# Three stage openings of a hybrid mixer and expert layer: W_in loaded by columns, state-space coefficients moved, first expert weights loaded in the planning stage

**Profiler page.** The page is one execution under the profiler, slowest core; times in us unless marked ns, Lnnn a source line. Parts: engine busy times, 40 slices in busy tenths (PEclk is TensorE's granted clock), DMA queues, the critical chain, the costliest instruction groups (busy, mean ns, idle before and its releaser), DMA issues. The chain is left out here.

```text
span 3932.4 us, 66218 instructions
## 1 busy us (share of the span) xinstructions
PE 3682.6 (94%) x19155; PEld 3048.6 (78%) x19156; DVE 2293.3 (58%) x4783; ACT 1213.2 (31%) x2704; POOL 1538.5 (39%) x1253
## 2 busy tenths in 40 slices
PE   5999999999999497999994999999999999999998
PEld 4888888888888386888883778888788888888886
DVE  4666666666565684566668645452636466453674
ACT  4333333333333242222222222323232232233332
POOL 1222222323232100000001656665667677666553
PEclk9999999999999698999995999999999999999999
DMA  3000010000010103333333756664656677554664
GB/s 126 31 23 32 21 32 21 32 21 32 21 32 16 66 27 124 129 128 133 128 116 121 239 170 193 183 212 122 199 151 204 179 219 225 177 176 140 193 202 112
DMA packets 174472, 463.03 MB, mean 118 GB/s; under 512 B 17920, under 2 KB 29124, under 8 KB 173896
## 3 DMA queue, kind: packets, MB, share of 16 engines
q1 hardware_dynamic: 144024, 362.77, 27.2%
q0 software_dynamic: 30400, 99.68, 10.6%
HBM read 341.25 MB, written 121.67 MB: 118 GB/s over the span
## 5 line engine op out<-in xcount | busy, mean ns | idle before, releaser
L2102 DVE CAST w_hi<-w_raw 128x2048 fp32r<-128x2048 f32 x192 | 297.8, 1551 | 661.2 <-ACTq L2250 346.6
L2306 PE MATMUL e_bank<-w_hi,e_xT_hi 128*128 x1520 | 615.5, 405 | 44.5 <-DVE w_lo L2104 22.7
L2308 PE MATMUL e_bank<-w_hi,e_xT_lo 128*128 x1520 | 603.8, 397 | 0.0
L2307 PE MATMUL e_bank<-w_lo,e_xT_hi 128*128 x1520 | 603.4, 397 | 0.0
L754 PE MATMUL a_bank<-a_w_hi,a_xT_hi 128*128 128x512 f32 (+1 forms) x1280 | 498.3, 389 | 36.9 <-DVE a_xT_lo L545 36.9
L2104 DVE TENSOR_TENSOR w_lo<-w_raw,w_hi 128x2048 fp32r<-128x2048 f32 x192 | 512.0, 2666 | 6.6
L756 PE MATMUL a_bank<-a_w_hi,a_xT_lo 128*128 128x512 f32 (+1 forms) x1280 | 483.8, 378 | 0.0
L755 PE MATMUL a_bank<-a_w_lo,a_xT_hi 128*128 128x512 f32 (+1 forms) x1280 | 480.9, 376 | 0.0
L2306 PEld LDWEIGHTS e_bank<-w_hi,e_xT_hi 128*128 128x128 f32 x1520 | 288.6, 190 | 121.5 <-issue 58.8
L2166 POOL DMA_INDIRECT x_dram<-ys,icol x95 | 248.4, 2614 | 266.5 <-ACTq L2253 252.9
L2308 PEld LDWEIGHTS e_bank<-w_hi,e_xT_lo 128*128 128x128 f32 x1520 | 288.0, 189 | 68.3
(11 more groups left out here) (408 smaller groups left out, 6814.4 us busy)
## 6 DMA issues: line engine op xcount, KB each, us to landing
w_raw<-in_w_gate SPq DMA_DIRECT2D x64, 1024.0 KB, 5.6
w_raw<-in_w_up SPq DMA_DIRECT2D x64, 1024.0 KB, 6.2
w_raw<-in_w_down SPq DMA_DIRECT2D x64, 1024.0 KB, 5.6
a_x<-in_x SPq DMA_DIRECT2D x32, 512.0 KB
m_x<-in_x SPq DMA_DIRECT2D x32, 512.0 KB, 4.7
x_dram<-m_x SPq DMA_DIRECT2D x32, 512.0 KB, 2.6
xn_dram<-m_xn SPq DMA_DIRECT2D x32, 512.0 KB, 2.9
w_raw<-x_dram SPq DMA_DIRECT2D x32, 512.0 KB, 5.3
```

What stands on the lines that cost most here:

```text
L2102: V.tensor_copy(w_hi[:, part, :], raw[r][:]).then_inc(w_hi_ready, 1)
L2306: nc.tensor.matmul(out[:], lhs_hi[:, k, :], hi, start=k == 0, stop=False)
L2307: nc.tensor.matmul(out[:], lhs_hi[:, k, :], lo, start=False, stop=False)
L2308: ins = nc.tensor.matmul(out[:], lhs_lo[:, k, :], hi, start=False, stop=k == blocks - 1)
```

**Old kernel.**

| quantity | value |
|---|---|
| time, median of 3 runs | 3936.08 us (3935.4 to 3938.45) |
| the profiled execution's own time | 3935.1 us |
| its span in the trace | 3932.4 us |
| TensorE matmul busy | 3682.6 us, 94% |
| VectorE, ScalarE, GpSimd busy | 58%, 31%, 39% |
| mean granted TensorE clock | 0.967 |
| DMA engines' mean busy share, 0 to 46 us | 0.79, at 254 GB/s |
| TensorE busy, 0 to 46 us | 1.97 us |
| TensorE busy, 1320 to 1369 us (state space opens) | 1.44 us |
| TensorE busy, 2119 to 2143 us (experts open) | 1.94 us |

**Computes.**

```python
h = rmsnorm(x, norm_mix_g)
z = h @ w_in                      # 1024 x 2312
aq, ak, av, su, cq, ck, cv, ci, cf, co, gu, gv = split(z)
y_a = sliding_window_sink_attention(aq, ak, av, sinks)
y_b = s5_mixer(su, ...)           # dt = exp(log_dt); a_bar = exp((a_re + i a_im) * dt)
                                  # b_bar = (a_bar - 1) / a * b; scan over the sequence
y_c = mlstm_mixer(cq, ck, cv, ci, cf, co, ...)
y_d = sgu_mixer(gu, gv, ...)
x = x + concat[y_a, y_b, y_c, y_d] @ w_out
h = rmsnorm(x, norm_ffn_g)
x = x + hier_moe(h)               # 32 experts, 1024 x 512 gate and up, 512 x 1024 down
return rmsnorm(x, norm_final_g)
```

**Change tried.** Three openings are altered.

1. W_in is loaded in 40 pieces, column block by column block (four of 512 columns, one of 264). The staging buffers are now `mix`, `ge`, `wT`, `cv` and `qk`, so `z` is free, and TensorE projects a column block of tile 0 once its eight pieces are split. Tile 0's evictions are interleaved with the splits.
2. The loads, the two exponentials and the angle of the state space move into the last tiles of the first stage, ahead of the tails of tiles 28, 29 and 30 on VectorE. Within the state-space stage the coefficients of the first quad come before the level powers, and the `oo` half has a semaphore of its own.
3. The first three halves of expert 0's weights are loaded at the start of the planning stage, into raw buffers kept from there on; and GpSimd's first subtraction for tile 0 comes ahead of the gather for tile 1.

```diff
+def exponential(V, chain, s5, out, x):
...
+def angle(V, chain, s5):
...
-def project_and_mix(nc, io, u_dram, mix_dram):
+def project_and_mix(nc, io, u_dram, mix_dram, s5):
...
-        QUARTER = ZW // 4
-        pieces = [(k, h * QUARTER) for k in range(KD) for h in range(4)]
-        staging = [z[:, h * QUARTER:(h + 1) * QUARTER] for h in range(4)] + [mix[:, 0:QUARTER]]
-        assert QUARTER <= 3 * GW
+        pieces = [(k, c, w) for c, w in ZCHUNKS for k in range(KD)]
+        flat = lambda a: a[:].rearrange("p h n -> p (h n)")
+        staging = [mix[:, 0:ZCHUNK], ge[:], flat(wT), flat(cv), flat(qk)]
...
             load_x(1)
+            for name in ("ldt", "are", "aim", "sign"):
+                sp.dma_start(s5[name][:], io[name]).then_inc(s5_in, 16)
...
-                act.wait_ge(weights_in, ALL_IN)
-                evac_xT(0)
+                    if n == KD - 1:
+                        act.wait_ge(weights_in, ALL_IN)
+                        evac_xT(0)
+                    elif k == KD - 1 and c >= ZCHUNKS[2][0]:
+                        evac_z(0, n // KD - 2)
                 act.wait_ge(xn_ready, 3)
                 square(1)
+                evac_z(0, 3)
                 act.wait_ge(w_lo_ready, len(pieces))
-                for n in range(len(ZCHUNKS)):
-                    evac_z(0, n)
+                evac_z(0, 4)
...
+            s5_steps = Chain(dve, s5_chain)
             for t in range(TILES - 4, TILES - 1):
+                if t == TILES - 4:
+                    dve.wait_ge(s5_in, 16 * 4)
+                    exponential(nc.vector, s5_steps, s5, s5["dt"][:], s5["ldt"][:])
+                elif t == TILES - 3:
+                    s5_steps(nc.vector.tensor_tensor(s5["mag"][:], s5["are"][:], s5["dt"][:], ALU.mult))
+                    exponential(nc.vector, s5_steps, s5, s5["mag"][:], s5["mag"][:])
+                else:
+                    angle(nc.vector, s5_steps, s5)
                 tail(t, n)
...
                 transpose_x(0)
-                pe.wait_ge(w_lo_ready, len(pieces))
+                for n in range(len(ZCHUNKS)):
+                    pe.wait_ge(w_lo_ready, KD * (n + 1))
+                    project(0, n)
                 pe.wait_ge(sgu_masked, 1)
-                for n in range(len(ZCHUNKS)):
-                    project(0, n)
                 transpose_x(1)
...
             dve.sem_inc(powers_ready, 1)
...
+            def coefficients(i):
+                o, z = oo[i % 2][:], zz[i % 2][:, :, 0:L, :]
+                chain(V.tensor_tensor(z, over_steps(bb1, i), over_channels(rr, i), ALU.mult))
+                chain(V.tensor_tensor(term[:], over_steps(bb2, i), over_channels(ri, i), ALU.mult))
+                chain(V.tensor_tensor(z, z, term[:], ALU.add))
+                dve.sem_inc(coeffs, 1)
...
+                chain(V.tensor_tensor(o, o, term[:], ALU.add))
+                dve.sem_inc(outs_ready, 1)
+
+            dve.wait_ge(reversed_ready, 2 * L)
+            coefficients(0)
             chain(V.tensor_copy(qr[:, 0, :], pr[:, L, :]))
             chain(V.tensor_copy(qi[:, 0, :], pi[:, L, :]))
             for n in range(1, LEVELS):
...
+                if e == 0:
+                    pe.wait_ge(outs_ready, i + 1)
                 nc.tensor.matmul(B1[:, P:2 * P], zz[j][:, e, L // 2:L, :],
...
+            for m, half in ((0, 0), (0, 1), (1, 0)):
+                load_weights(sp, io, raw, raw_in, 0, m, half)
             sp.dma_start(x2_dram[SEQ:SEQ + P, :], io["x"][0:P, :]).then_inc(trash_out, 16)
...
+            for m, half in ((1, 1), (2, 0), (2, 1)):
+                load_raw(0, m, half)
+            with sp.Fori(1, NE) as e:
+                for m in range(3):
                     for half in range(2):
...
             def prologue():
                 gather(0, 0)
+                split_x(0, 0)
                 gather(1, 1)
-                split_x(0, 0)
```

More of the change, by code:

```diff
@@ L111, in bc, with round_to_int @@
     return ap.unsqueeze(2).to_broadcast([ap.shape[0], ap.shape[1], n])
-def project_and_mix(nc, io, u_dram, mix_dram):
+def round_to_int(V, chain, out, x):
+    chain(V.tensor_scalar(out, x, 12582912.0, None, ALU.add))
+    chain(V.tensor_scalar(out, out, 12582912.0, None, ALU.subtract))
+def exponential(V, chain, s5, out, x):
+    ex, en, en2, ei, ep, es = (s5[n] for n in ("ex", "en", "en2", "ei", "ep", "es"))
+    chain(V.tensor_scalar(ex[:], x, -104.0, 89.0, ALU.max, ALU.min))
+    chain(V.tensor_scalar(en[:], ex[:], 1.4426950408889634, None, ALU.mult))
+    round_to_int(V, chain, en[:], en[:])
+    chain(V.scalar_tensor_tensor(ex[:], en[:], -0.693359375, ex[:], ALU.mult, ALU.add))
+    chain(V.scalar_tensor_tensor(ex[:], en[:], 2.12194440e-4, ex[:], ALU.mult, ALU.add))
+    chain(V.tensor_scalar(ep[:], ex[:], 1.0 / 40320, None, ALU.mult))
+    for c in (5040, 720, 120, 24, 6, 2, 1):
+        chain(V.scalar_tensor_tensor(ep[:], ep[:], 1.0 / c, ex[:], ALU.add, ALU.mult))
+    chain(V.tensor_scalar(ep[:], ep[:], 1.0, None, ALU.add))
+    chain(V.tensor_scalar(en2[:], en[:], 0.5, None, ALU.mult))
+    round_to_int(V, chain, en2[:], en2[:])
+    chain(V.tensor_tensor(en[:], en[:], en2[:], ALU.subtract))
+    for n in (en, en2):
+        chain(V.tensor_scalar(es[:], n[:], 127.0, 8388608.0, ALU.add, ALU.mult))
+        chain(V.tensor_copy(ei[:], es[:]))
+        chain(V.tensor_tensor(ep[:], ep[:], ei[:].bitcast(F32), ALU.mult))
+    chain(V.tensor_copy(out, ep[:]))
+def angle(V, chain, s5):
+    en, th = s5["en"], s5["th"]
+    chain(V.tensor_tensor(th[:], s5["aim"][:], s5["dt"][:], ALU.mult))
+    chain(V.tensor_scalar(en[:], th[:], 0.15915494309189535, None, ALU.mult))
+    round_to_int(V, chain, en[:], en[:])
+    chain(V.scalar_tensor_tensor(th[:], en[:], -6.28125, th[:], ALU.mult, ALU.add))
+    chain(V.scalar_tensor_tensor(th[:], en[:], -0.0019340515136718750, th[:], ALU.mult, ALU.add))
+    chain(V.scalar_tensor_tensor(th[:], en[:], -1.2556659146e-06, th[:], ALU.mult, ALU.add))
+    chain(V.tensor_scalar(th[:], th[:], 3.1415925, -3.1415925, ALU.min, ALU.max))
+def project_and_mix(nc, io, u_dram, mix_dram, s5):
     semaphores = []
@@ L273, in project_and_mix @@
         pool_mix_chain = sem("a_pool_mix_chain")
+        s5_in, s5_chain = sem("s5_in"), sem("s5_chain")
         LOADS = [(ident, io["ident"]), (gate_b, io["gate_b"]),
@@ L321, in _ @@
             load_x(0)
-            for n, (k, c) in enumerate(pieces):
+            for n, (k, c, w) in enumerate(pieces):
                 if n == len(staging):
@@ L505, in prologue @@
                 square(0)
-                for n, (k, c) in enumerate(pieces):
+                for n, (k, c, w) in enumerate(pieces):
                     act.wait_ge(piece_in[n % len(staging)], 16 * (n // len(staging) + 1))
-                    nc.scalar.activation(w_hi[:, k, c:c + QUARTER], staging[n % len(staging)], ACT.Copy,
+                    nc.scalar.activation(w_hi[:, k, c:c + w], staging[n % len(staging)][:, 0:w], ACT.Copy,
                                          scale=g_mix[:, k:k + 1]).then_inc(w_hi_ready, 1)
-                act.wait_ge(weights_in, ALL_IN)
-                evac_xT(0)
+                    if n == KD - 1:
[3 more added lines that the diff above has]
+                        evac_z(0, n // KD - 2)
                 act.wait_ge(xn_ready, 3)
                 square(1)
+                evac_z(0, 3)
                 act.wait_ge(w_lo_ready, len(pieces))
-                for n in range(len(ZCHUNKS)):
-                    evac_z(0, n)
+                evac_z(0, 4)
             run_slots(act, slot, prologue)
@@ L530, in _ @@
             dve.wait_ge(gain_in, 16)
[L532 to L539, removed]
             def evac_xT(t):
@@ L719, in tail @@
                                         bc(hrs[:], DH), ALU.mult).then_inc(mix_ready, 1)
-            evac_xT(0)
+            for n, (k, c, w) in enumerate(pieces):
+                dve.wait_ge(w_hi_ready, n + 1)
+                nc.vector.scalar_tensor_tensor(w_lo[:, k, c:c + w], staging[n % len(staging)][:, 0:w], g_mix[:, k:k + 1],
+                                               w_hi[:, k, c:c + w], ALU.mult, ALU.subtract).then_inc(w_lo_ready, 1)
+                if n == KD - 1:
+                    evac_xT(0)
+            dve.wait_ge(weights_in, ALL_IN)
+            nc.vector.tensor_tensor(sgu_w[:], sgu_w[:], tri[:].unsqueeze(1).to_broadcast([P, HEADS, P]), ALU.mult)\
+                .then_inc(sgu_masked, 1)
             n = head(0, 0, 0, True, True)
@@ L879, with state_space @@
 out_factor = lambda k: (1.0, 0.5, 0.5, 0.25)[k // 2]
-def state_space(nc, io, u_dram, y_dram, w_out_hi, w_out_lo):
+def state_space(nc, io, u_dram, y_dram, w_out_hi, w_out_lo, s5):
     semaphores = []
@@ L905, in state_space @@
         swap = sb("swap_sb", [P, P])
-        sign = sb("sign_sb", [P, 1])
+        sign, are, aim, mag, th, ex, en, en2 = (s5[n] for n in ("sign", "are", "aim", "mag", "th", "ex", "en", "en2"))
         idt = sb("idt_sb", [P, 2 * P])
         dskip = sb("dskip_sb", [P, G])
```

(72 more changed lines are left out.)

4 lines of the change are left out of this document (1 added, 3 removed).

**Outcome.** Change in run time: -0.54%.

The changed kernel takes 3914.05 us (median of 5 runs, 3913.21 to 3920.4) against 3936.08 us, 22.0 us less; the ratio is 0.9946, with a 95% interval of 0.9935 to 0.9957. It is faster, inside the range of 3896 to 3917 us, and 8 us short of the 30 us forecast. Its profiled execution took 3913.75 us, with a span of 3911.8 us.

The account below looks back on a forecast made before the run. TensorE, busy 94% of the span, was taken as the bound, so gains come only where three stages open with it idle: 20 + 2 + 8.5 - 0.5 = 30 us, 3936 - 30 = 3906 us, range 3896 to 3917 us.

Parts of the forecast that it names:

- First opening: First stage: four of five column blocks multiplied while W_in loads, about 6 us left behind the last piece; gain 20 us.
- The moved steps inside the first stage: First stage: moved steps, 5.5 us a tile, fall in a VectorE gap of 4.92 us with slack behind; 0 to 1 us.
- The state-space opening: State space: VectorE about 10.5 us earlier, given back by level powers behind the coefficients; only 2 us come out.
- The experts' opening: Experts: the split chain TensorE waits for comes 7 us earlier and loses one short load wait; gain 8.5 us.
- The term for its start: Experts' opening: with three buffers full, VectorE starts near 2123.7 instead of 2130.35; the whole chain comes 7 us earlier.
- The other term, a load wait that falls away: Experts' opening: the split chain loses one short load wait; no separate size was given.

**Why the prediction was right on the whole and wrong in the state space.**

The main cause of the gain is that TensorE multiplies tile 0's column blocks while W_in is still loading. With the column load alone the kernel took 3919.58 us against 3936.64 us; in the changed kernel's trace TensorE's first product starts at 18.1 instead of 46.2 us, and tile 1's transposes at 52.8 instead of 74.6 us, a lead of 21.8 us. In the kernel with the column load alone the same transposes start at 53.2 us.

- **First opening, forecast 20 us: right.** The step was that only the last, narrow column block, its eviction and tile 1's norm stay behind the load, about 6 us. Tile 1's transposes came 5.6 us after the last split (47.2 to 52.83), the last 1.41 us of it a wait for tile 1's norm on GpSimd. Between blocks the splits held TensorE by 0.3, 1.4 and 2.0 us. Forty pieces instead of 32 ended the splits at 47.2 instead of 44.8 us, 2.4 us later, where 2 us were forecast.

- **The moved steps inside the first stage, forecast 0 to 1 us: right.** The step set 5.5 us of moved work against a wait of 4.92 us on VectorE. In the first tile that has it, the moved exponential took 6.4 us, and the copy behind it then ran without a wait. TensorE still took 38.8 us from tile to tile there, as in its other fast tiles. Its waits in that stretch are of the same length in both traces (the longest, for the log of the forget gate, 6.3 us in both).

- **The state-space opening, forecast 2 us saved: wrong, 4.0 us were lost; the clock was left out.** The step said that VectorE gains about 10.5 us, that the level powers standing now behind the coefficients give it back through ScalarE, and that `uT` is evicted 2 us sooner. All this happened: `turned` started 31.1 instead of 29.5 us after the stage's start, `uT` was evicted 41.4 instead of 43.6 us after it. What was left out is what TensorE does then. Its transposes now stand 18 us ahead of the states, alone; its clock was low when the states began and stayed at 1.2 GHz for 15 us. Before, with the transposes directly ahead, it was at full clock 4 us after the first of them. From first states to first level product it took 20.2 instead of 13.6 us, and the opening ended 4.0 us later, not 2 earlier. With 145 extra transposes that keep TensorE busy up to the states (and its loop over the quads written out), those 20.2 us became 13.2; with 72, which left 9.7 us idle ahead of the states in the same written-out loop, they were 19.7. So the low clock is what was lost from the first states on; with it gone the opening ended after 55.5 us, against 58.7 before. That the gap alone brings it is not shown: in both traces with an idle gap ahead of the states the clock rose late, and in four of the five where the states follow the first transposes directly it rose within 5 us of these, but in the fifth, with ScalarE evicting `uT` first, it stayed low for 30 us. The Trainium skill, in "TensorE: Matmul & The Clock Gate", section "What's actually happening", says that the throttled state is the default and activity releases it. The traces agree for the fall: with 72 extra transposes the granted clock was 0.99 in their last 7 us and 0.50 behind 9.7 us of idleness. For the rise they differ from it: TensorE's rows fill 14.8 of the changed kernel's 15 us, and the clock stayed at half.

- **What held the opening.** Putting only the level powers back ahead of the coefficients took 17.4 us out of it (first level product 45.4 instead of 62.7 us after the stage's start), and the kernel took 3896.7 us against 3936.6, the fastest here. Against the kernel before, that opening is 13.3 us shorter: by the rows 9.3 us are the moved exponentials and angle, and about 3.9 us that TensorE's transposes no longer wait for the `oo` coefficients, a step that the forecast doesn't name. No run takes these two apart. In the changed kernel the new order gave back all 13.3 us and 4 us more, 7.0 us of it all through the clock. The chain is level powers on VectorE, 32 turned matrices and a split of W_out on ScalarE (10.4 us), eviction of `uT`, states on TensorE. With ScalarE evicting `uT` first, the states began 24.0 instead of 42.5 us after the start, which shows that the order on ScalarE was the wait; only 8.8 us of it reached the level products, since the evictions for the quad's second pair of groups still stood behind the turned matrices (a wait of 4.15 us) and the clock stayed low throughout.

- **The experts' opening, forecast 8.5 us, measured 5.8: right in its mechanism, mis-sized.** The split chain on VectorE does decide when block 1 starts, and it came 5.8 us earlier relative to the stage's start (36.1 instead of 41.9 us). The term for its start was too large: I had VectorE start 0.3 us after the stage, and it started 2.4 us after it, against 6.95 us before, a gain of 4.6 and not 6.6 us. The other term, a load wait that falls away, was 0.97 us; the chain from the first cast to the gate product of block 1 shrank by 1.2 us, from 34.9 to 33.7. Even as forecast, 6.6 and 0.97 add to 7.6 and not to 8.5. The chain still loses time to GpSimd: a cast of 1.22 us took 3.37 us while GpSimd subtracted for 2.49 us. The Trainium skill, "GPSIMD Engine Reference", section "Specifications", says that GpSimd's way into SBUF is shared with VectorE; the trace agrees, with 2.15 us lost on that cast. How the early loads and GpSimd's moved subtraction share the gain isn't shown by any run; the first gate product of block 0 came 7.1 us earlier, of which the chain let 5.8 through.

- **The total.** 21.8 from the first opening, -1.2 on the way to the state space, -4.0 there, -0.3 up to the experts, 5.8 there and -1.5 behind make 20.6 us between the profiled executions; the medians differ by 22.0. The forecast was 30. The state space's term is 6 us off and the experts' 2.7; nothing large is missing beside them. The -1.2 us on the way to the state space are the lower clock: in the first stage a tile takes 38.7 or 40.3 us, in a slow one some products take 0.63 instead of 0.40 us, and the changed kernel had one slow tile more. Which tiles are slow differs between the traces (the lead was 13.9 us at its lowest). That the total comes so near the sum of the openings is in part luck. The -1.5 us behind the experts' opening are of the same size and stay unexplained.

In total time the cost of the state-space part is not shown: the kernel with it undone took 3913.5 us, ratio 0.9944 (0.9928 to 0.9959), against 0.9946 for the changed one. It rests on the stage's own times in the traces, where the merge stage's first product comes 214.2 us after the state space's start in the changed kernel and 210.3 us with that part undone.

**What to carry to other kernels.**

Weights that feed a first product by columns should be loaded by columns: the products then run under the load, and what stays exposed is the work behind the last piece, here 5.6 us. When work is taken out of an opening, follow what each in-order engine does next to the operation that the path needs; steps swapped on one engine can hand the whole gain to a queue on another, here 17 us. And where an early piece of TensorE's work is torn from the rest by a gap, price the clock of what follows as well as the wait, here 7.0 us. Look for a gain at the end of the stage too: of those 7.0 us, 2.7 were left there once the gap was filled, and of the 8.8 us from evicting `uT` first, 3.0.

**What the runs showed of the hardware that I hadn't expected.**

TensorE's clock can stay at 1.2 GHz through long stretches that the rows show as nearly full: 14.8 us of 15 in the changed kernel, and 25.5 us of 30 with `uT` evicted first, in both with the stage's state and Toeplitz products behind its transposes. It can also fall to 1.2 GHz with TensorE busy: in the last quad with 145 extra transposes (0.50 over 5 us with 5.00 us busy), and for some 3 us in single tiles of the first stage, at 1.6 us each. With 145 extra transposes in a row it was high soon: the mean granted clock was 0.93 over their 18 us. It was low again after 9.7 us of idleness. What of the activity raised it can't be told from these runs.

Preloaded weights don't start a stage at once either: VectorE's first cast came 2.4 us after the stage's first DMA issue in all six kernels with the early loads; what fills that time isn't shown.
